# Expert scatter of a two-layer encoder: gated high and low parts and a 0/1 selection in place of a float32 product

## The edit

Banks 6 and 7 are each written out twice. ScalarE multiplies a bank by the gate of each slot and rounds it to the one-pass format (`y_hi`), then VectorE forms bank times gate minus `y_hi` (`y_lo`). The transposed selection passes through Sign, which makes it 0 or 1; a second pass over it sums its row into the gate. The scatter becomes eight one-pass products, high and low part into the same bank. `selT` moves to the end of `zone_y`, `y_hi` and `y_lo` lie over parts of `zone_t` and `zone_p`, and the final gain is loaded into `zone_s`.

```diff
--- before.py
+++ after.py
@@ -264,10 +264,13 @@
         zone_k2 = xh[:, 0:4 * T]
         zone_v2 = xh[:, 4 * T:4 * T + TT * 512]
         zone_y = sb("zone_y", 6 * T)
+        selT = nc.alloc_sbuf_tensor_at("selT", [P, T], F32R, offset=nc.sbuf_base - 4 * 4 * T)
         zone_p = sb("zone_p", 4 * TT * T)
         m_hi = nc.alloc_sbuf_tensor_at("m_hi", [P, KD * T], F32R, offset=nc.sbuf_base - 4 * KD * T)
+        y_lo = nc.alloc_sbuf_tensor_at("y_lo", [P, D], F32R, offset=nc.sbuf_base - 4 * KD * T)
         zone_t = sb("zone_t", 4 * TT * T)
         m_lo = nc.alloc_sbuf_tensor_at("m_lo", [P, KD * T], F32R, offset=nc.sbuf_base - 4 * KD * T)
+        y_hi = nc.alloc_sbuf_tensor_at("y_hi", [P, D], F32R, offset=nc.sbuf_base - 4 * KD * T)
         zone_s = sb("zone_s", 2 * 512)
         cf = sb("cf", C_KEEP)
         cb = sb("cb", NB16, BF16)
@@ -305,7 +308,7 @@
         rb, wr = cur[:, N_RB:N_RB + 20], cur[:, N_WR:N_WR + KD * 20]
         square = zone_y[:, 4 * T:6 * T].rearrange("p (s t) -> p s t", s=2)
         root = xh[:, 0:4 * T].rearrange("p (i t) -> p i t", t=T)
-        fin = zone_p[:, 0:D]
+        fin = zone_s[:, :]
         pre = zone_s[:, :].rearrange("p (s n) -> p s n", s=2)
         ident = cf[:, C_IDENT:C_IDENT + P]
         swap = cf[:, C_SWAP:C_SWAP + P]
@@ -317,11 +320,10 @@
         maskC = bcol(C_MASKC, C_GROUPS * TT * T).rearrange("p (g t k) -> p g t k", g=C_GROUPS, t=TT)
 
         xgT = zone_p[:, D:2 * D].rearrange("p (c s) -> p c s", c=KD)
-        y_e = zone_t[:, 0:D]
         hT = zone_t[:, D:D + 512].rearrange("p (f s) -> p f s", f=KF)
         sig = zone_t[:, D + 512:D + 1024]
         hid = zone_y[:, 0:512]
-        selT = zone_y[:, 512:768]
+        gate_scratch = zone_y[:, 1280:1280 + T]
         sel = zone_y[:, 768:1024].rearrange("p (t s) -> p t s", t=TT)
         selg = zone_y[:, 1024:1280].rearrange("p (t s) -> p t s", t=TT)
         over_a = zone_q2[:, 0:256].rearrange("p (j e) -> p j e", j=N_OVER)
@@ -337,6 +339,7 @@
         ss, std, rstd = small(2), small(2), small(2)
         ss4 = small(8).rearrange("p (t n) -> p t n", t=TT)
         eps1, eps2, unused = small(1), small(1), small(1)
+        gate_of = small(1)
         lam_pr, lam_e = small(2), small(2)
         nmx = small(4 * 2).rearrange("p (s t) -> p s t", s=4)
         raw = small(4 * 2).rearrange("p (s t) -> p s t", s=4)
@@ -371,7 +374,7 @@
             branch_pe mix_v mix_p sum_v m_hi_s m_lo_v out_pe h_v
             logit_pe rexp_s rd_v asg_v rank_pe pos_v over_v list_seen
             m_sel_v m_selg_v m_xt m_xgT_v m_h m_sig_s m_hid_v m_ht m_hT_s m_st m_selT_s
-            m_y m_y_s m_y_v m_sc m_add_v""".split()
+            m_y m_y_s m_y_v m_gate_s m_sc m_add_v""".split()
         S = {n: sem(n) for n in names}
         landed_early = [sem(f"landed_early{i}") for i in range(3)]
         landed = [sem(f"landed{i}") for i in range(RING)]
@@ -960,8 +963,8 @@
                     landed_unit(2, r, l, 2)
                     pe.wait_ge(S["m_hT_s"], r + 1)
                     if not first:
-                        pe.wait_ge(S["m_y_s"], r)
-                        pe.wait_ge(S["m_y_v"], r)
+                        pe.wait_ge(S["m_y_s"], r * 2)
+                        pe.wait_ge(S["m_y_v"], r * 2)
                     for dh in range(2):
                         for f in range(KF):
                             if pair:
@@ -979,12 +982,15 @@
 
                     pe.wait_ge(S["m_selT_s"], r + 1)
                     for dh in range(2):
-                        pe.wait_ge(S["m_y_v" if dh else "m_y_s"], r + 1)
+                        pe.wait_ge(S["m_y_s"], r * 2 + dh + 1)
+                        pe.wait_ge(S["m_y_v"], r * 2 + dh + 1)
                         for tt in range(TT):
                             if dh:
                                 pe.wait_ge(S["m_add_v"], r * 4 + tt + 1)
-                            pe.matmul(bank[2 + tt][:, :], selT[:, tt * P:tt * P + P], y_e[:, dh * 512:dh * 512 + 512],
-                                      start=True, stop=True).then_inc(S["m_sc"], 1)
+                            pe.matmul(bank[2 + tt][:, :], selT[:, tt * P:tt * P + P], y_hi[:, dh * 512:dh * 512 + 512],
+                                      start=True, stop=False)
+                            pe.matmul(bank[2 + tt][:, :], selT[:, tt * P:tt * P + P], y_lo[:, dh * 512:dh * 512 + 512],
+                                      start=False, stop=True).then_inc(S["m_sc"], 1)
 
                 def unit(r, l, pair, no):
 
@@ -1211,11 +1217,15 @@
                     act.wait_ge(S["m_ht"], r + 1)
                     nc.scalar.activation(zone_t[:, D:D + 512], bank[2][:, :], ACT.Copy).then_inc(S["m_hT_s"], 1)
                     act.wait_ge(S["m_st"], r + 1)
-                    nc.scalar.activation(selT, bank[3][:, 0:T], ACT.Copy).then_inc(S["m_selT_s"], 1)
+                    nc.scalar.activation(selT[:, :], bank[3][:, 0:T], ACT.Sign).then_inc(S["m_selT_s"], 1)
+                    nc.scalar.activation(gate_scratch, bank[3][:, 0:T], ACT.Copy, accum_out=gate_of).then_inc(S["m_gate_s"], 1)
 
                 def y_out(r):
-                    act.wait_ge(S["m_y"], r * 2 + 1)
-                    nc.scalar.activation(y_e[:, 0:512], bank[6][:, :], ACT.Copy).then_inc(S["m_y_s"], 1)
+                    act.wait_ge(S["m_gate_s"], r + 1)
+                    for dh in range(2):
+                        act.wait_ge(S["m_y"], r * 2 + dh + 1)
+                        nc.scalar.activation(y_hi[:, dh * 512:dh * 512 + 512], bank[6 + dh][:, :], ACT.Copy,
+                                             scale=gate_of).then_inc(S["m_y_s"], 1)
 
                 def unit(r):
                     gate(r)
@@ -1544,8 +1554,11 @@
                     V.tensor_tensor(hid, bank[5][:, :], sig, ALU.mult).then_inc(S["m_hid_v"], 1)
 
                 def y_out(r):
-                    dve.wait_ge(S["m_y"], r * 2 + 2)
-                    V.tensor_copy(y_e[:, 512:1024], bank[7][:, :]).then_inc(S["m_y_v"], 1)
+                    for dh in range(2):
+                        dve.wait_ge(S["m_y_s"], r * 2 + dh + 1)
+                        V.scalar_tensor_tensor(y_lo[:, dh * 512:dh * 512 + 512], bank[6 + dh][:, :], gate_of,
+                                               y_hi[:, dh * 512:dh * 512 + 512].bitcast(F32), ALU.mult,
+                                               ALU.subtract).then_inc(S["m_y_v"], 1)
 
                 def add(r):
                     for dh in range(2):
```

## The program it belongs to

```python
combine = jnp.sum(jax.nn.one_hot(eid, N_EXPERTS, dtype=jnp.float32) * top_w[..., None], axis=1)
out = jnp.zeros_like(xf)
for e in range(N_EXPERTS):
    h = jax.nn.silu(xf @ w1[e]) * (xf @ w3[e])
    out = out + combine[:, e:e + 1] * (h @ w2[e])
```

## Where the time went without the edit

| what | value |
|---|---|
| span of the profiled execution | 1242.1 us |
| median of the timed runs | 1246.35 us |
| TensorE matmul busy | 1167.2 us (94%) |
| VectorE busy | 569.4 us (46%) |
| ScalarE busy | 363.6 us (29%) |
| scatter products (L986), records, busy | 136, 67.3 us |
| a float32 matmul record of 128x512 (L986), median | 592 ns |
| a one-pass fp32r matmul record of 128x512 (L705, w_lo with xn_hi), mean | 389 ns |
| ScalarE activation of 128x512 (L1212), mean | 597 ns |
| VectorE copy of 128x512 (L1548), mean | 692 ns |
| 480 to 520 us: TensorE busy, granted clock, loads | 39.26 us of 40, 1.00, 393 GB/s |

### Its profile

One profiled execution on the slowest core, in us unless ns is written; L12 is line 12 of the kernel. 1 busy time (PEld: TensorE's weight loads), 2 busy tenths in 40 slices (PEclk: granted clock), 3 DMA queues, 4 the chain that ended last, 5 costly groups with the idle time before them and its releaser, 6 DMA issues.

```text
span 1242.1 us, 18526 instructions
## 1 busy us (share of the span) xinstructions
PE 1167.2 (94%) x6868; PEld 812.6 (65%) x6868; DVE 569.4 (46%) x1022; ACT 363.6 (29%) x673; POOL 84.4 (7%) x72
## 2 busy tenths in 40 slices
PE   4999999999979999999979999999999799999997
PEld 4988888889964444434459989888889644443343
DVE  3487865553452322222244778664535433222222
ACT  3445453323421111111034444533324311111111
POOL 3130110010000000000013201100000000000000
PEclk9999999999989999999989999999999899999999
DMA  9783332226779699999767532332167887999993
GB/s 290 220 304 136 133 136 72 102 82 229 261 276 361 258 392 394 393 394 393 298 238 227 174 136 92 134 115 103 68 203 262 315 311 297 368 393 394 394 394 136
DMA packets 153788, 306.77 MB, mean 247 GB/s; under 512 B 22544, under 2 KB 32848, under 8 KB 153584
## 3 DMA queue, kind: packets, MB, share of 16 engines
q1 hardware_dynamic: 152496, 303.37, 67.5%
q0 software_dynamic: 928, 1.34, 0.6%
q10 hardware_dynamic: 288, 1.05, 0.2%
HBM read 305.33 MB, written 2.95 MB: 248 GB/s over the span
## 4 chain that ended last, share of the span: by engine, by line
PE 72%; DMA 12%; DVE 6%; SPq 4%; issue 4%; ACT 2%; DVEq 0%; ACTq 0%
PE bank L705 24%; PE bank L938 15%; DMA ring<-in_w 10%; PE bank L969 6%; PE bank L841 5%; PE bank L907 4%; PE bank L862 3%; PE bank L986 2%; SPq L468 2%; PE bank L813 2%; DMA copies<-in_na_rpb 2%; SPq L458 2%; PE bank L758 2%; PE bank L778 1%; PE bank L754 1%
## 5 line engine op out<-in xcount | busy, mean ns | idle before, releaser
L1283 DVE TENSOR_TENSOR w_lo<-ring,w_hi 128x1024 fp32r<-128x1024 f32 x148 | 181.6, 1243 | 182.8 <-ACT w_hi L1047 181.5
L938 PE MATMUL bank<-ring,zone_p 128*64 128x512 f32 x928 | 214.1, 602 | 9.1 <-DMA ring<-in_w 7.0
L705 PE MATMUL bank<-xn_hi,w_hi 128*128 128x256 f32 x832 | 212.7, 293 | 8.6 <-DVE xn_lo L1303 8.6
L1047 ACT ACTIVATE w_hi<-ring 128x1024 fp32r<-128x1024 f32 x148 | 153.9, 1058 | 181.9 <-PE bank L705 149.2
L705 PE MATMUL bank<-xn_lo,w_hi 128*128 128x256 f32 x832 | 205.4, 284 | 0.0
L705 PEld LDWEIGHTS bank<-xn_hi,w_hi 128*128 128x128 f32 x832 | 160.1, 192 | 12.4 <-DVE xn_lo L1303 9.4
L938 PEld LDWEIGHTS bank<-ring,zone_p 128*64 128x64 f32 x928 | 69.6, 138 | 141.2 <-issue 128.8
L705 PEld LDWEIGHTS bank<-xn_lo,w_hi 128*128 128x128 f32 x832 | 160.4, 193 | 0.7
L705 PE MATMUL bank<-xn_hi,w_lo 128*128 128x256 f32 x832 | 116.9, 283 | 0.0
L969 PE MATMUL bank<-ring,zone_t 128*64 128x512 f32 x512 | 113.4, 595 | 0.0
L705 PEld LDWEIGHTS bank<-xn_hi,w_lo 128*128 128x128 f32 x832 | 107.5, 192 | 0.0
(11 more groups left out here) (220 smaller groups left out, 1507.9 us busy)
## 6 DMA issues: line engine op xcount, KB each, us to landing
ring<-in_w SPq DMA_DIRECT2D x90, 2048.0 KB, 16.9
ring<-in_w_in SPq DMA_DIRECT2D x32, 2048.0 KB, 9.0
early<-in_w SPq DMA_DIRECT2D x6, 2048.0 KB, 11.5
ring<-in_w_o SPq DMA_DIRECT2D x8, 1024.0 KB, 9.8
ring<-in_w SPq DMA_DIRECT2D x6, 1024.0 KB, 12.2
ring<-in_w_pa SPq DMA_DIRECT2D x2, 2048.0 KB, 7.5
ring<-in_w_pb SPq DMA_DIRECT2D x2, 2048.0 KB, 7.6
zone_b<-copies SPq DMA_DIRECT2D x48, 64.0 KB, 2.8
```

Source lines behind the costliest of these rows:

```text
L705: last = pe.matmul(o, lhs, rhs, start=(first and k == ks[0] and w is w_h and x_ is xn_hi3), stop=(done and low == 1 and k == ks[-1]))
L938: last = pe.matmul(o[i * CAP:i * CAP + CAP, :], xgT[:, k, i * CAP:i * CAP + CAP], w[i][:, k, :], start=(k == 0), stop=(k == KD - 1))
L1047: nc.scalar.activation(part_of(w_hi, n, half), weights_of(n, half), ACT.Copy).then_inc(S["hi_s"], 1)
L1283: V.tensor_tensor(part_of(w_lo, n, half), weights_of(n, half), part_of(w_hi, n, half).bitcast(F32), ALU.subtract).then_inc(S["lo_v"], 1)
```

## Measured

Slower: a run takes 0.69% more time than it did.

The changed kernel takes 1255.87 us (median of 4 runs, 1253.78 to 1258.09) against 1246.43 us before (4 runs, 1245.17 to 1247.23): the ratio is 1.0069, with a 95% interval of 1.005 to 1.0088, or 9.4 us more. The profiled execution has a span of 1256.4 us against 1242.1 us before.

A forecast was written before the change was run, and what follows sets the result against it. Weight loads and a nearly full TensorE bound the expert stage; seven units of 1.9 us (13.3 us) less 3.5 and 1.7 us leave 8 us per layer, 16 to 17 us in all; predicted 1261 us, range 1246 to 1268.

The forecast's parts named there:

- TensorE and the weight loads run nearly level, with a few microseconds to spare per layer.: Expert stage: loads at 391 to 394 GB/s, TensorE nearly as full, waiting only 7.0 us for weights in both layers.
- The saved microsecond is waited away, and the next unit begins 0.2 us later.: Scatter's second half: it waits for the adds, near 576.25, so the next unit begins near 578.2 instead of 577.98.
- The new wait lets the granted clock fall.: TensorE between scatter halves: a wait of about 2.3 us in every unit makes the granted clock fall.
- It falls in every unit and costs about 1.7 us each time.: Products behind each scatter's wait: about 1.7 us more per unit, sized by 8.78 against 7.09 us after 2.12 us idle.
- The same loss in both layers.: Expert stage: 8 us lost per layer, 16 to 17 us in all with the last adds' delay.
- The last adds: Kernel's end: the last adds were expected 0.3 us later.
- The rival in which the clock holds: Expert stage: if the granted clock holds, loads still set the pace and the time is 1247 us; no separate chance given.

## Afterwards

### Why the prediction was right in its direction and too high in its size

The forecast was 1261 us in a range of 1246 to 1268 us, with slower the likeliest; 1255.87 us was measured. The main cause of the 9.4 us is the granted clock of TensorE: it falls to half speed after most scatters, because the change leaves TensorE idle 1.94 us between the two halves of a scatter, between short one-pass products, where it idled 0.37 us between float32 products. With that stretch filled by seven useless products, and nothing else altered, the clock held after every scatter and the kernel took 1248.0 us, 1.2 us above the kernel before. The forecast's own sum, 16 to 17 us on top of 1246.35 us, makes about 1263 us; the 1261 us that it states lies 2 us below that without a reason given. Point by point:

- *TensorE and the weight loads run nearly level, with a few microseconds to spare per layer.* Right. TensorE's own pace was 29.59 us a unit, seven of them 207.1 us, and layer two's seven took 213.27 us: 6.1 us to spare, forecast as 5.2 us (3.5 us of waits and 1.7 us of slow products behind one). After the change TensorE waited 0.5 us instead of 7.0 us for weights ahead of the products with w1 and w3.
- *The saved microsecond is waited away, and the next unit begins 0.2 us later.* Right in kind: 0.35 us where the clock held. Its terms were off on both sides. The adds were forecast 2.54 us after the scatter's start and came at 2.40 us (1.61 us before the change). ScalarE's high part took 0.69 us, not the 0.60 us of a plain copy, and VectorE's low part 0.75 us, not 0.69 us, but VectorE starts each operation before the record of the last one ends (the adds 0.89 us after the start of a selection of 0.97 us), where the forecast added whole records and 0.16 us more. The second half of the scatter then took 1.49 us, and the forecast had left 1.2 us for it. Why it takes that long is not shown. With the earlier adds, and a first half that ended 1.20 us after its start instead of about 1.0 us, TensorE idled 1.94 us and not 2.3 us. The Trainium skill, "ScalarE: Activation LUTs", section "What ACT_TABLE_LOAD costs", states that each operand that is a pointer to a value per partition adds about 93 ns; this trace agrees, with 0.688 us against 0.597 us once the gate is such an operand.
- *The new wait lets the granted clock fall.* Right, and shown by the filled stretch: clock 0.96 without and 1.00 with the seven useless products over layer two's seven steps, while the adds came just as late, 2.40 us after the scatter's start.
- *It falls in every unit and costs about 1.7 us each time.* This step missed. It was sized by one idle stretch of 2.12 us before products at half speed, and the new stretch is shorter, 1.94 us. The clock fell in 10 of 14 steps, and each fall cost 1.1 to 1.5 us in layer two. There part of the half-speed time lay over the second half of the scatter, which then took at most 2.0 us instead of 1.5 us, far less than twice as long; where one useless product stood in the stretch and the fall came wholly behind the scatter, a step was 31.42 us against 29.72 us, the 1.7 us that was forecast. A layer-two unit grew by 1.33 us on average (216.44 us over seven, less 29.59 us); 1.9 us was forecast. Seven times 1.33 us less the 6.1 us to spare is 3.2 us for that layer, where the forecast had 8 us; this is the term that made the forecast too high.
- *The same loss in both layers.* Missed. Layer one lost 5.8 us and layer two 3.2 us. Over its first seven steps layer one lost 3.7 us; the other 2.1 us came in a further unit that only layer one has. The step to its scatter grew from 29.63 to 31.52 us, as the clock fell at its start too. The last adds came 0.1 to 0.2 us later, forecast as 0.3 us.

The rival in which the clock holds gave 1247 us; with the stretch filled, that is about what was measured, so the whole of the question was whether and how often the clock would fall. Moving VectorE's gated selection ahead of its second low part cut the idle stretch to 1.05 us and gave 1245.5 us, the same as before the change within its interval. Even then the cheaper products bring nothing that can be measured: units became up to 0.76 us shorter, and TensorE waited 12.6 us for weights instead of 7.0 us, as the loads set the pace.

### What to carry to other kernels

Cheaper products on TensorE are worth what the stage's last wait leaves of them: before replacing them, follow the chain by which their output bank comes free again, here ScalarE, then VectorE, then the adds. If that chain grows longer while the products get shorter, TensorE idles between them, and the price is not only the wait but also the products behind it at half speed. What spare time the stage has against its loads is worked out first, since it pays for the first microseconds of any such loss. And work that is not part of the chain goes where its engine waits anyway: with the gated selection moved into VectorE's wait for ScalarE, the changed kernel went from 1255.9 to 1245.5 us.

### What the runs showed of the hardware that was not expected

The granted clock does not follow the length of one idle stretch alone. Falls after scatters, of 14 between full units, by the idle stretch in front of their second half (one trace each):

| idle us | products around it | falls |
|---|---|---|
| 0.35 | one-pass, seven useless products ahead | 0 |
| 1.05 | one-pass, VectorE's selection moved ahead | 0 |
| 1.71 | one-pass, one useless product ahead | 8 |
| 1.94 | one-pass (the changed kernel) | 10 |
| 1.82 | float32 (the kernel before, two spare copies on VectorE) | 0 |
| 2.04 | float32 (the same with a small third copy) | 3 |

The waits for weights lie between long runs of float32 products. After four of 1.78 to 1.80 us, in the kernel with seven useless products, the clock held; after the two of 2.11 and 2.12 us in the kernel before it fell.

Even one length does not always end alike. In the kernel with the selection moved, the expert products waited 2.66 to 2.69 us for weights four times, and the clock fell after three of these waits and held after one. Here are one of the three and the one that held (8.78 us against 7.09 us for the same work):

```profile
523.19 8.78 PE L941 MATMUL bank<-ring,zone_p 128*64 128x512 f32 x32 [2.66 <-DMA ring<-in_w]
...
1215.04 7.09 PE L941 MATMUL bank<-ring,zone_p 128*64 128x512 f32 x32 [2.69 <-DMA ring<-in_w]
```

The Trainium skill, "TensorE: Matmul & The Clock Gate", section "A second HAM failure mode: psum-queue depth-cycling", tells of a kernel whose TensorE idled briefly between groups of matmuls often enough for the clock to swing; this case agrees, with 10 falls in 14 steps at 1.94 us idle each. Whether the one-pass format or only the smaller amount of work next to the idle stretch (about 1.2 us ahead of it against 1.98 us) makes it fall at a shorter idle stretch was not tried, and stays open. So does what decides between a fall and none at one and the same length.
